# Queries computed turned, the last head's output stored by groups, and the halves of the attention's output added on VectorE, in a streaming encoder step

## The chip, the cores and the metric

One core of a Trainium2 chip runs the whole program. The metric is the device time of one execution in microseconds (us), compared by the median of several executions.

## What is computed

One step of an encoder with two layers over 1024 prompt frames and 8 running streams of 16 frames each; together they are nine tiles of 128 tokens, of width 1024, with 16 heads of 64. The first layer uses forgetting attention over projected queries, keys and values and the streams' caches. After its feed-forward network the result is normalised and projected once to a shared K/V; the second layer uses band attention over it with its own queries. Cut to what matters:

```python
q, k, v, lf = fox_project(rms_norm(h, g_attn[0]), w_a_in[0], b_a_f[0])
h = h + merge_heads(fox_attention(q, k, v, lf)) @ w_a_out[0]
h = h + swiglu(rms_norm(h, g_ffn[0]), w_gate_up[0], w_down[0])
kb, vb = shared_kv(h, g_kv, w_kv)
q = split_heads(rms_norm(h, g_attn[1]) @ w_b_q[0])
h = h + merge_heads(band_attention(q, kb, vb, rel_bias[0])) @ w_b_out[0]
h = h + swiglu(rms_norm(h, g_ffn[1]), w_gate_up[1], w_down[1])
y = rms_norm(h, g_final)
```

## The kernel before

**Stages.** The program runs one block after another: `dense_block` "qkv" (L227), `attention_block` "fox" (L815), `out_ffn_block` "ffn0" (L1443, the output projection and then the network), then `dense_block` "band_in", `attention_block` "band" and `out_ffn_block` "ffn1", which also makes the final norm, and a last empty block in which SP waits for two stores (`kept`). In the trace a name's prefix tells the block, as `qkvw_acc`, `band_inw_acc`, `ffn_bank`. Each block has one program per engine. Every DMA is issued by SP, in the order of SP's program: an issue that waits holds up all that follow it. The residual `h` stays in SBUF.

**Numbers in two parts.** Every operand of a large product is split into a high and a low part, and `product` (L212 to L217) makes three matmuls: high by high (L215), high by low (L216), low by high (L217). ACT writes high parts, VectorE (DVE) low parts.

**The dense blocks** go through chunks of 512 output columns: "vqqkkv" in the first, "vkkqqv" in the second (v values, q queries, k keys). A chunk is nine token tiles of 24 matmuls of 512 columns, with the tokens as the stationary operand, into three rotating accumulators `acc`. `empty` copies a tile to `stage` (ACT); values and keys are stored from there. A tile of a query or key chunk is then turned: four 128x128 transposes on PE into `kt` (`turn_tile`, L355), high part `th` (ACT), low part `tl` (DVE), and stored by heads (`turned_stores`, eight DMAs, L442) one tile later. Beside each of the first eight tiles of a key chunk a tile of the streams' cached keys (256 KB) is loaded into one of two buffers `craw` (L488), turned by PE (L386), split and stored (L485). The raw weights of the next chunk (`wraw`, 2 MB) are loaded by one DMA near the beginning of a chunk, once the present ones are split.

**The end of an attention.** A head's output is made in five groups of query tiles; DVE copies each group from PSUM to `att` (L1241), and `store_head` (L1017) stores a head when all five are there, by two DMAs (the two halves `u`, to be added later; L1020). Before the last head's store SP issues the second half of the projection's weights, `next_w[1]` (2 MB, L1040). At the end SP waits until all stores have landed (L1043). Every engine passes to the next block together.

**The output projection.** SP loads each tile's two halves of the attention's output (`fetch`, L1779, two DMAs of 512 KB, four buffers `att_raw`). DVE inverts the softmax sums; GpSimd (POOL) spreads them into rows (L1922) and adds the two halves (`sums_spread`, L1928); PE turns the rows; DVE scales (`att_scale`, L2157), ACT makes the high part and DVE the low (`att_low`, L2164). Meanwhile DVE makes the low parts of the projection's weights (`out_low`, L2149), of which `att_scale(0)` and `att_low(0)` stand among the first eight. `project` then makes 48 matmuls of 512 columns for each tile.

**The down projection** is the last stage of the network: 77 steps in seven products (a Strassen-like scheme), each of four or five token tiles of three matmuls (`down`, L2516). After a product's last step DVE adds each tile to the residual (L2333, L2349), ACT and POOL make the final norm's scale, and DVE writes the output row (L1422).

## Time and profile before

| | us |
|---|---|
| median of 3 executions (lowest to highest) | 3026.85 (3026.01 to 3027.43) |
| the profiled execution, and its span | 3022.7, 3021.0 |
| PE busy | 2879.4 (95%) |
| DVE busy | 1702.4 (56%) |
| ACT busy | 1202.8 (40%) |
| POOL busy | 928.5 (31%) |
| mean granted clock of PE | 0.982 |

The span is the time from the first to the last recorded instruction of the profiled execution. A busy share is a mean over stages with different limits, so what a stage's work is worth is read from that stage's rows. In a row of the timeline the first number is the start, the second the duration (several instructions of one kind in a run are one row, with their count behind the x), and in brackets stands the idle time ahead of it and what ended that. An SPq row is a DMA's issue on SP; its landing comes later.

### The profile page before, as it was taken

Reading aid. Unit: us, or ns where it says so; the run is one execution under the profiler, and the core shown is the slowest. Engines: PE = TensorE matmul, PEld = TensorE weight load, DVE = VectorE, ACT = ScalarE, POOL = GpSimd, SP = SyncE. Lnnn points to the kernel's source line nnn. Section 1 sums busy time; section 2 is a strip of 40 time slices with the busy share of each in tenths; the row PEclk is TensorE's granted clock in tenths of the full one; section 3 lists DMA queues with packets and bytes.
Section 4 is the critical chain, followed back from the end, with each engine's and each line's share of the span. In section 5 each row is a group of like instructions: output and inputs, shape, how many; then the busy total and the mean of one; then the engine's idle time right before and its main releaser. Section 6 shows DMA issues by size and latency. Waiting matters only on the chain. (4 is left out here: it accounts for less than half of the span.)

```text
span 3021.0 us, 48072 instructions
## 1 busy us (share of the span) xinstructions
PE 2879.4 (95%) x17652; PEld 2604.1 (86%) x17652; DVE 1702.4 (56%) x3238; ACT 1202.8 (40%) x2588; POOL 928.5 (31%) x1170
## 2 busy tenths in 40 slices
PE   8999999979899999999989999999799999999998
PEld 7777788868799999988878887888688999999886
DVE  3222178875656665557733212888566666555675
ACT  4222267752422322244433223777333222223443
POOL 1000088854345545400000000443344545442001
PEclk9999999989999999999999999999899999999999
DMA  4689677744565542265226986876432554325542
GB/s 146 168 224 247 185 264 240 261 146 127 182 203 168 181 126 74 79 225 175 85 77 191 249 212 188 302 252 214 145 112 72 181 168 162 90 66 178 183 129 108
DMA packets 479512, 512.42 MB, mean 170 GB/s; under 512 B 41216, under 2 KB 354592, under 8 KB 475056
## 3 DMA queue, kind: packets, MB, share of 16 engines
q1 hardware_dynamic: 479280, 509.36, 54.4%
q8 instruction: 142, 2.33, 0.3%
q14 instruction: 90, 0.74, 0.1%
HBM read 334.13 MB, written 188.87 MB: 173 GB/s over the span
## 5 line engine op out<-in xcount | busy, mean ns | idle before, releaser
L215 PE MATMUL ffn_bank<-ffn_x,ffn_w 128*128 128x320 f32 (+1 forms) x2464 | 734.9, 298 | 19.3 <-DVE ffn_p L2240 6.3
L217 PE MATMUL ffn_bank<-ffn_x,ffn_w 128*128 128x320 f32 (+1 forms) x2464 | 732.7, 297 | 0.0
L216 PE MATMUL ffn_bank<-ffn_x,ffn_w 128*128 128x320 f32 (+1 forms) x2464 | 732.6, 297 | 0.0
L215 PEld LDWEIGHTS ffn_bank<-ffn_x,ffn_w 128*128 128x128 f32 x2464 | 471.0, 191 | 21.9 <-issue 13.8
L216 PEld LDWEIGHTS ffn_bank<-ffn_x,ffn_w 128*128 128x128 f32 x2464 | 471.2, 191 | 0.1
L217 PEld LDWEIGHTS ffn_bank<-ffn_x,ffn_w 128*128 128x128 f32 x2464 | 471.0, 191 | 0.0
L215 PE MATMUL ffn_bank<-ffn_dw,ffn_dx 128*128 128x512 f32 x704 | 274.1, 389 | 2.5 <-DVE ffn_dx L2322 2.5
L216 PE MATMUL ffn_bank<-ffn_dw,ffn_dx 128*128 128x512 f32 x704 | 273.9, 389 | 0.0
L217 PE MATMUL ffn_bank<-ffn_dw,ffn_dx 128*128 128x512 f32 x704 | 273.9, 389 | 0.0
L2037 ACT ACTIVATE ffn_u<-ffn_u 128x256 f32<-128x256 f32 x88 | 39.2, 445 | 404.3 <-DVE ffn_u L2252 404.3
L1908 POOL TENSOR_TENSOR ffn_s<-ffn_s,ffn_p 128x256 f32<-128x256 f32 x88 | 88.4, 1005 | 351.5 <-DVE ffn_p L2249 351.5
L2219 DVE TENSOR_TENSOR ffn_w<-ffn_raw,ffn_w 128x512 fp32r<-128x512 f32 x132 | 123.2, 933 | 103.8 <-ACT ffn_w L2020 103.8
L215 PE MATMUL qkvw_acc<-qkvw_h,qkv_xh 128*128 128x512 f32 x432 | 174.1, 403 | 0.0
L215 PE MATMUL band_inw_acc<-band_inw_h,band_in_xh 128*128 128x512 f32 x432 | 172.8, 400 | 0.0
L217 PE MATMUL qkvw_acc<-qkvw_h,qkv_xl 128*128 128x512 f32 x432 | 170.1, 394 | 0.0
L216 PE MATMUL qkvw_acc<-qkvw_l,qkv_xh 128*128 128x512 f32 x432 | 169.9, 393 | 0.0
L217 PE MATMUL band_inw_acc<-band_inw_h,band_in_xl 128*128 128x512 f32 x432 | 169.2, 392 | 0.0
L216 PE MATMUL band_inw_acc<-band_inw_l,band_in_xh 128*128 128x512 f32 x432 | 168.5, 390 | 0.0
L215 PEld LDWEIGHTS ffn_bank<-ffn_dw,ffn_dx 128*128 128x128 f32 x704 | 132.1, 188 | 30.7 <-issue 3.3
L217 PEld LDWEIGHTS ffn_bank<-ffn_dw,ffn_dx 128*128 128x128 f32 x704 | 132.1, 188 | 27.4
L216 PEld LDWEIGHTS ffn_bank<-ffn_dw,ffn_dx 128*128 128x128 f32 x704 | 132.1, 188 | 27.3
L2219 DVE TENSOR_TENSOR ffn_w<-ffn_wr,ffn_w 128x512 fp32r<-128x512 f32 x132 | 108.8, 824 | 64.2 <-ACT ffn_w L2020 64.2
(278 smaller groups left out, 6462.0 us busy)
## 6 DMA issues: line engine op xcount, KB each, us to landing
ffn_raw<-in_w_gate_up SPq DMA_DIRECT2D x88, 512.0 KB, 6.0
ffn_tw<-in_w_down SPq DMA_DIRECT2D x88, 256.0 KB, 3.7
down_sums<-ffn_tw SPq DMA_DIRECT2D x88, 256.0 KB, 2.9
ffn_dr<-down_sums SPq DMA_DIRECT2D x88, 256.0 KB, 2.6
ffn_ar<-attn_turned SPq DMA_DIRECT2D x36, 512.0 KB, 5.4
fox_ks<-k_split SPq DMA_DIRECT2D x16, 1088.0 KB, 5.0
band_ks<-k_split SPq DMA_DIRECT2D x16, 1088.0 KB, 5.3
ffn_dr<-in_w_down SPq DMA_DIRECT2D x66, 256.0 KB, 3.1
```

The lines of the kernel that those rows point to most:

```text
L215: pe.matmul(out, xh, wh, start=first, stop=False, skip_group_check=joined)
L216: pe.matmul(out, xh, wl, start=False, stop=False, skip_group_check=joined)
L217: return pe.matmul(out, xl, wh, start=False, stop=last, skip_group_check=joined)
L1908: pool.tensor_tensor(out=s0[f % 2][:, cols], in0=s0[f % 2][:, cols], in1=p1[:, cols], op=ALU.mult).then_inc(hid0_done, 1)
L2037: act.activation(u2[:, cols], u2[:, cols], ACT.Silu).then_inc(s1_done, 1)
L2219: dve.tensor_tensor(ring(k, 1), src, f32(ring(k, 0)), ALU.subtract).then_inc(wl_ready, 1)
```

## The change

1. In a query chunk the weights are the stationary operand: 12 tiles (four of 128 features by three spans of 384 tokens) of 24 matmuls of 384 columns. The result is already turned. `query_high` (ACT) and `query_low` (DVE) read it from PSUM, and four DMAs a tile (`query_stores`) store it, each to both places where the halves need it. Only keys are still turned.
2. The next chunk's raw weights are loaded in four DMAs of 512 KB, ahead of tiles 1 to 4.
3. `store_last_head` stores the last head by its five groups. Once the first group (tiles 0 and 1) has landed, SP loads the first two tiles of the output projection (`OutStart.load`) into memory that is free by then, and then stores the other groups. Their landing is waited for in the next block.
4. In the output projection DVE adds the two halves, in `att_scale`. The sums are inverted in two parts, and `project` begins when the first half of a tile's low part is there.
5. The last four steps of the down projection are done tile by tile rather than step by step.
6. The last block is gone; the last `out_ffn_block` waits for the two stores.

```diff
@@ dense_block
+    def tiles_of(kind):
+        return NQ if kind == "q" else NT
...
+                    if kinds[n] == "q":
+                        feats, rows = slice(t // SPANS * P, (t // SPANS + 1) * P), slice(t % SPANS * SPAN, (t % SPANS + 1) * SPAN)
+                        last = product(pe, acc[:, t % 3, 0:SPAN], wh[:, c, feats], wl[:, c, feats],
+                                       xh[:, c, rows], xl[:, c, rows], c == 0, c == KC - 1)
...
+            def query_high(act, ck, t):
+                act.wait_ge(acc_ready, begun(ck.n) + t + 1)
+                wait_turned_slot(act, ck, t)
+                act.activation(th[:, t % NTS, 0:SPAN].bitcast(F32R), acc[:, t % 3, 0:SPAN], ACT.Copy, scale=SCALE
+                               ).then_inc(th_done, 1)
+
+            def query_low(dve, ck, t):
+                dve.wait_ge(th_done, ck.before["halves"][0] + t + 1)
+                dve.scalar_tensor_tensor(tl[:, t % NTS, 0:SPAN].bitcast(F32R), acc[:, t % 3, 0:SPAN], SCALE,
+                                         th[:, t % NTS, 0:SPAN], ALU.mult, ALU.subtract).then_inc(q_used, 1)
...
-                        if n + 1 < chunks:
-
-                            sp.wait_ge(wl_ready, KC * (n + 1))
-                            sp.dma_start(wraw[:], w_of(n + 1)).then_inc(raw_loaded, 16)
-                        for t in range(NT):
+                        for t in range(tiles_of(kind)):
+                            if n + 1 < chunks and 1 <= t <= PIECES:
+
+                                if t == 1:
+                                    sp.wait_ge(wl_ready, KC * (n + 1))
+                                part = slice((t - 1) * KC // PIECES, t * KC // PIECES)
+                                sp.dma_start(wraw[:, part, :], w_of(n + 1)[:, part, :]).then_inc(raw_loaded, 16)
@@ attention_block
+                def store_last_head():
+
+                    hd = HEADS - 1
+                    for x in range(GH):
+                        _, tiles, _ = GROUPS_OF[GH * hd + x]
+                        cols = slice(tiles[0] * P, (tiles[-1] + 1) * P)
+                        sp.wait_ge(o_done, GH * hd + x + 1)
+                        for u in range(2):
+                            sp.dma_start(out_d[u, hd * HD:(hd + 1) * HD, cols], att[hd % 2][u * HD:(u + 1) * HD, cols]
+                                         ).then_inc(then.late_stored if x else then.first_stored, 16)
+                        if x == 0:
...
+                            sp.wait_ge(then.first_stored, 32)
+                            then.load(sp)
...
-                    store_head(hd)
-                for b in range(2):
-                    sp.wait_ge(att_stored[b], 16 * HEADS)
+                    if hd < HEADS - 1:
+                        store_head(hd)
+                store_last_head()
@@ out_ffn_block
-                for n in range(RAW):
+                start.all_stored(sp)
+                for n in range(start.TILES, RAW):
                     fetch(n)
...
-                    x = att_raw[n % RAW]
-                    pool.wait_ge(att_in[n % RAW], 32 * (n // RAW + 1))
-                    for half_ in range(2):
-                        part = slice(4 * half_, 4 * half_ + 4)
-                        pool.tensor_tensor(out=x[:, 0, part], in0=x[:, 0, part], in1=x[:, 1, part], op=ALU.add
-                                           ).then_inc(added, 1)
...
+                    if turn_of[t] == 0:
+                        start.all_stored(act)
...
+                        dve.tensor_tensor(part, part, other, ALU.add).then_inc(added, 1)
...
-                dve.reciprocal(inv[:], sums[:]).then_inc(inv_ready, 1)
+                for part in (slice(0, 2), slice(2, NT)):
+                    dve.reciprocal(inv[:, part, :], sums[:, part, :]).then_inc(inv_ready, 1)
...
-                    pe.wait_ge(al_ready, 2 * n + 2)
+                    pe.wait_ge(al_ready, 2 * n + 1)
...
+                            if half_ == 0 and c == KC // 2:
+                                pe.wait_ge(al_ready, 2 * n + 2)
...
-                for x in range(STEPS):
-                    down(x)
+                for x in range(STEPS - BY_TILE):
+                    down(x, range(tiles_in(x)))
+                for j in range(tiles_in(STEPS - 1)):
+                    for x in range(STEPS - BY_TILE, STEPS):
+                        down(x, (j,))
@@ build
+    def query_stores(i, j, cols, high, low):
+
+
+        out = []
+        for dst, part in ((qh_d, high), (ql_d, low)):
+            for hh in range(2):
+                to = dst[i * 8 + 2 * j + hh].rearrange("(u r) n -> r u n", u=2)[:, :, cols]
+                src = None if part is None else part[hh * HD:(hh + 1) * HD].rearrange("r (o n) -> r o n", o=1)
+                out.append((to, src if src is None else src.to_broadcast([HD, 2, src.shape[2]])))
+        return out
```

How the order on SP stands at the end of the second attention, before the change. `attn_turned` is the attention's output in memory, `band_att` a head's output on the chip, `ffn_ar` a tile's raw halves in the next block:

```order
L1020 DMA attn_turned<-band_att_23348 64x1152 x2
L1020 DMA attn_turned<-band_att_23347 64x1152 x2
L1040 DMA second_w_23328<-in_w_b_out 128x8x512
L1020 DMA attn_turned<-band_att_23348 64x1152 x2
L988 UNCONDITIONAL_BRANCH
L1736 UNCONDITIONAL_BRANCH
L1779 DMA ffn_ar_28733<-attn_turned 128x8x128 x2
L1779 DMA ffn_ar_28734<-attn_turned 128x8x128 x2
```

And after it:

```order
L1118 DMA attn_turned<-band_att_23326 64x1152 x2
L1118 DMA attn_turned<-band_att_23325 64x1152 x2
L1138 DMA second_w_23306<-in_w_b_out 128x8x512
L1102 DMA attn_turned<-band_att_23326 64x256 x2
L875 DMA band_then_att_23304<-attn_turned 128x8x128 x2
L875 DMA band_then_att_23305<-attn_turned 128x8x128 x2
L1102 DMA attn_turned<-band_att_23326 64x256 x6
L1102 DMA attn_turned<-band_att_23326 64x128 x2
L1065 UNCONDITIONAL_BRANCH
L1837 UNCONDITIONAL_BRANCH
L1880 DMA ffn_ar_28732<-attn_turned 128x8x128 x2
```

The loads of the first two tiles moved from the next block to a place between the first group's store and the other eight stores; all of these stand behind the 2 MB of weights.

The order on DVE at the beginning of the output projection, before the change (`ffn_wol` are the low parts of the projection's weights, `ffn_ar` is scaled in place, `ffn_a` holds a tile's high and low parts):

```order
L2352 RECIPROCAL ffn_inv<-all_sums 128x144
L2149 TENSOR_TENSOR ffn_wol_28723<-second_out_w,ffn_woh_28725 128x512 x5
L2157 TENSOR_TENSOR ffn_ar_28733<-ffn_bank,ffn_ar_28733 128x512 x2
L2149 TENSOR_TENSOR ffn_wol_28723<-second_out_w,ffn_woh_28725 128x512 x2
L2164 TENSOR_TENSOR ffn_a_28736<-ffn_ar_28733,ffn_a_28736 128x512 x2
```

And after it:

```order
L2458 RECIPROCAL ffn_inv<-all_sums 128x32
L2458 RECIPROCAL ffn_inv<-all_sums 128x112
L2249 TENSOR_TENSOR ffn_wol_28722<-second_out_w,ffn_woh_28724 128x512 x5
L2259 TENSOR_TENSOR band_then_att_23304<-band_then_att_23304 128x512
L2262 TENSOR_TENSOR band_then_att_23304<-ffn_bank,band_then_att_23304 128x512
L2259 TENSOR_TENSOR band_then_att_23304<-band_then_att_23304 128x512
L2262 TENSOR_TENSOR band_then_att_23304<-ffn_bank,band_then_att_23304 128x512
L2249 TENSOR_TENSOR ffn_wol_28722<-second_out_w,ffn_woh_28724 128x512 x2
L2269 TENSOR_TENSOR ffn_a_28733<-band_then_att_23304,ffn_a_28733 128x512 x2
```

Two additions joined the two scalings, and the reciprocal became two instructions; the rest kept its order.

## Rows read from the trace of the kernel before

**Rows 1.** The page's part 1: busy us, share of the span, instructions of each engine.

```profile
PE 2879.4 (95%) x17652; PEld 2604.1 (86%) x17652; DVE 1702.4 (56%) x3238; ACT 1202.8 (40%) x2588; POOL 928.5 (31%) x1170
```

**Rows 2.** Stretches: us, busy us of each engine (instructions), PE's clock, DMA share, GB/s.

```profile
222.00:231.00 9.00, 9.00 (x34) 7.27 (x33) 0.69 (x1) 1.08 (x2) 0.00 (x0) 0.69 0.88 230
1718.00:1771.50 53.50, 53.50 (x257) 44.29 (x255) 12.07 (x19) 15.37 (x28) 0.00 (x0) 1.00 0.88 221
2142.30:2255.00 112.70, 112.68 (x546) 94.65 (x547) 69.05 (x75) 31.56 (x52) 45.01 (x41) 0.98 0.37 112
```

**Rows 3.** PE's timeline, a tile of a query chunk (start, us, instruction).

```profile
1765.57 0.48 PE L215 MATMUL band_inw_acc<-band_inw_h,band_in_xh 128*128 128x512 f32 x1
...
1767.74 0.39 PE L215 MATMUL band_inw_acc<-band_inw_h,band_in_xh 128*128 128x512 f32 x1
...
1770.46 0.39 PE L215 MATMUL band_inw_acc<-band_inw_h,band_in_xh 128*128 128x512 f32 x1
...
1771.51 0.48 PE L215 MATMUL band_inw_acc<-band_inw_h,band_in_xh 128*128 128x512 f32 x1
```

**Rows 4.** PE's timeline in the network: the first of twelve of 320 columns, and the next.

```profile
2404.83 0.31 PE L215 MATMUL ffn_bank<-ffn_x,ffn_w 128*128 128x320 f32 x1
...
2406.59 0.28 PE L215 MATMUL ffn_bank<-ffn_x,ffn_w 128*128 128x256 f32 x1
```

**Rows 5.** PE's timeline in the second attention: a matmul of 384 columns and the next.

```profile
2107.61 0.34 PE L1291 MATMUL band_score<-band_ks,band_q 128*128 128x384 f32 x1
2107.79 0.28 PE L1314 MATMUL band_op<-band_st,band_vs 128*128 128x256 f32 x1
```

**Rows 6.** Groups by line: turns of cached keys; busy, mean ns | idle before, its releaser.

```profile
L386 PE MATMUL qkvw_ct<-all_ident,qkvw_craw 128*128 128x128 f32 x64 | 10.4, 287 | 6.9 <-DMA qkvw_craw<-in_cache_a_k 6.7
...
L386 PE MATMUL band_inw_ct<-all_ident,band_inw_craw 128*128 128x128 f32 x64 | 9.8, 275 | 1.6 <-DMA band_inw_craw<-in_cache_b_k 1.6
```

**Rows 7.** SP's timeline in a key chunk: the loads of two successive cached tiles.

```profile
280.75 0.60 SPq L488 DMA_DIRECT2D qkvw_craw<-in_cache_a_k  x1
...
287.27 0.62 SPq L488 DMA_DIRECT2D qkvw_craw<-in_cache_a_k  x1
```

**Rows 8.** DMA issues from 201.2 to 202.5: engine, count, KB, us to landing.

```profile
qkvw_raw<-in_w_a_in SPq DMA_DIRECT2D x1, 2048.0 KB, 9.9
...
out<-qkvw_stage SPq DMA_DIRECT2D x1, 256.0 KB, 10.1
```

**Rows 9.** SP's timeline at the end of the second attention and the next block's start.

```profile
2111.07 0.71 SPq L1040 DMA_DIRECT2D second_w<-in_w_b_out  x1
2122.16 1.09 SPq L1020 DMA_DIRECT2D attn_turned<-band_att  x2
2127.18 4.14 SPq L1779 DMA_DIRECT2D ffn_ar<-attn_turned  x4
```

**Rows 10.** Waits of SP at the attention's end: us, times, us each.

```profile
SPq L1043 <- DMA attn_turned<-band_att: 2.9, 1, 2.9
```

**Rows 11.** DVE's timeline from the last head's first group into the output projection.

```profile
2114.33 0.42 DVE L1241 COPY band_att<-band_op 128x256 f32<-128x256 f32 x1
...
2128.18 3.87 DVE L2149 TENSOR_TENSOR ffn_wol<-second_out_w,ffn_woh 128x512 fp32r<-128x512 f32 x5
...
2139.04 3.20 DVE L2164 TENSOR_TENSOR ffn_a<-ffn_ar,ffn_a 128x512 fp32r<-128x512 f32 x2
...
2195.16 1.29 DVE L2164 TENSOR_TENSOR ffn_a<-ffn_ar,ffn_a 128x512 fp32r<-128x512 f32 x2 [0.48 <-ACT ffn_a L1972]
```

**Rows 12.** PE's timeline: the last matmul of the program.

```profile
3005.57 0.39 PE L217 MATMUL ffn_bank<-ffn_dw,ffn_dx 128*128 128x512 f32 x1
```

**Rows 13.** DVE's timeline in the tail: the last step's operand, last residual, last output row.

```profile
2993.32 0.90 DVE L2322 TENSOR_TENSOR ffn_dx<-ffn_hxb,ffn_dx 128x576 fp32r<-128x576 f32 x2 [2.50 <-ACT ffn_dx L2056]
...
3011.32 0.68 DVE L2333 TENSOR_TENSOR all_h<-ffn_bank,all_h 128x512 f32<-128x512 f32 x1
...
3014.14 1.28 DVE L1422 SCALAR_TENSOR_TENSOR ffn_y<-all_h,ffn_rs,ffn_g_last 128x1024 f32<-128x1024 f32 x1 [0.74 <-POOL ffn_rs L1412]
```

More of the change, by code:

```diff
@@ L1479, in out_ffn_block @@
     WS, XS = 8, 4
+    BY_TILE = XS
     G1, G2 = (6, 7, 0, 2), (1, 3, 5, 4)
@@ L1566, in out_ffn_block @@
         raw_at = at[0]
-        att_raw = [take(f"ar{i}", [P, 2, KC, P], place=raw_at + 8 * KC * P * i) for i in range(RAW)]
+        att_raw = start.raw + [take(f"ar{i}", [P, 2, KC, P], place=raw_at + 8 * KC * P * i)
+                               for i in range(start.TILES, RAW)]
+        assert raw_at == start.AT
         att = [take(f"a{i}", [P, 2, KC, P], F32R) for i in range(RAW)]
@@ L2153, in att_scale @@
                     for half_ in range(2):
-                        part = att_raw[n % RAW][:, 0, 4 * half_:4 * half_ + 4, :]
+                        part, other = (att_raw[n % RAW][:, u, 4 * half_:4 * half_ + 4, :] for u in range(2))
+                        if half_ == 0 and n < start.TILES:
+                            dve.wait_ge(start.att_in[n], 32)
+                        elif half_ == 0:
+                            dve.wait_ge(att_in[n % RAW], 32 * (n // RAW + (n % RAW >= start.TILES)))
+                        dve.tensor_tensor(part, part, other, ALU.add).then_inc(added, 1)
                         dve.wait_ge(added, 2 * n + half_ + 1)
```

212 lines of the change are left out of this document (129 added, 83 removed).

## The prediction

> **What bounds the kernel now.** I read the page's totals first: TensorE (PE) is busy 95% of the span [rows 1]. So removed matmul time counts in full, and other work counts only where PE waits. Next I read the table of stretches by engine [rows 2], to tell a stage where PE never stops (a query chunk: 53.50 us busy of 53.50) from one with a low clock. Then PE's timeline for the pitch of each matmul width [rows 3 to 5]; the groups by line for what PE waited on in the dense blocks [rows 6]; and the issue times on SP [rows 7, 9], since one queue issues every load and store in program order. The ends of the attentions and of the program are read as chains [rows 9 to 13].
>
> **Query chunks (four).** A tile of 128 tokens now takes 1771.51 − 1765.57 = 5.94 us [rows 3]. Its 24 matmuls of 512 columns run at (1770.46 − 1767.74)/12 = 0.2267 us each, 5.44 together, so the four turns cost 0.50. A chunk is 9 × 5.94 = 53.5, and PE is its bound [rows 2]. The change makes it 12 × 24 = 288 matmuls of 384 columns and no turns. No 384-column stream stands in the trace in the dense form. The FFN's 320 columns run at (2406.59 − 2404.83)/12 = 0.1467 [rows 4]; on the straight line through 320 and 512, 384 columns take 0.1733. Twelve tiles are 49.9, so a chunk saves 3.55, four save **14.2**: 18.0 of turns go, 3.8 comes back because 288 matmuls pay more per-matmul overhead than 216. Bounds: the only 384-column matmul there is, in the attention, is followed after 0.18 by another shape [rows 5]: 51.8 a chunk, −6.5 in all; 0.170 would give −18.0. I take the line, since both its ends are streams of the same form.
>
> The line's slope, (0.2267 − 0.1467)/192 = 0.417 ns a column, leaves 0.2267 − 0.2133 = 13 ns a matmul beside its columns; that is the overhead meant. The Trainium skill (TensorE: Matmul & The Clock Gate, section Back-to-back issue gap) gives N/2.4 + 2.5 ns for a warm matmul alone: 215.8 ns at 512 and 162.5 at 384. By it the 72 extra matmuls would cost 0.2 a chunk instead of 0.96 and the total would be some 3 us lower; the trace's stream has 226.7, 11 ns above the rule, and the measurement decides.
>
> ACT and DVE now read the 384 columns from PSUM. Three accumulators give them over 8 us for a tile while PE needs 4.16 for one; ACT is busy 15.37 of the 53.50 now and DVE 12.07 [rows 2], so they are hidden. SP issues four stores a tile where it issued eight: at the key chunk's 6.52/10 = 0.65 a DMA [rows 7], 2.6 us in 4.16: hidden too.
>
> **Key chunks (four).** PE waited 6.7 us for the cached keys in the first dense block and 1.6 in the second [rows 6]. A late load has a reason in the rows: the next weights (2 MB) were issued at the chunk's start and landed after 9.9 us, and a store of 256 KB issued behind them landed only after 10.1 [rows 8], as if the queue were served in order. The longest stop was followed by 9 us at a granted clock of 0.69 [rows 2], between the levels of 1.2 and 2.4 GHz; at full clock the same work takes 6.2, so 2.8 was lost there. Loads of 512 KB at tiles 1 to 4 leave gaps that the keys can pass through. I count 6.7 + 1.6 + 2.8 = 11.1 as removable and leave 1.6 standing, since the second block shows that much even in its better order: **−9.5**. Bounds: −11.1; and +7.8, if SP, whose ten DMAs take 6.52 us for a tile [rows 7], sets the pace and the three further issues of each of four chunks fall on the path (12 × 0.65).
>
> **The two starts of the output projection.** Now the second attention's last head is copied as a whole and stored by two DMAs issued from 2122.16 to 2123.25; its landing is waited for 2.9 us, to 2126.15, and the next block's first load is issued at 2127.18 [rows 9, 10], 1.03 for the change of block. The first product comes at 2142.30 (with it the third stretch of rows 2 begins), 15.1 later. After the change, the first group is copied at 2114.33 + 0.42 = 2114.75 [rows 11], but its store stands behind 2 MB of projection weights issued at 2111.07 [rows 9]. By the 9.9 and 10.1 above it lands about 2121.3. SP waits for this; behind it on SP are four loads (4.14 now in the next block [rows 9]) and eight small stores at 1.09/2 = 0.55 (4.4). The last group is copied before that, so SP ends the block: 2121.3 + 4.1 + 4.4 + 1.0 = 2130.8, which is 3.7 **later**. Inside the block the tiles are there already. DVE's chain to the first product is then 0.2 of reciprocal, 3.87 of five low parts [rows 11], two additions and two scalings at 1.29/2 = 0.65 (2.6), two more low parts (1.5) and the first half of the tile's low part (0.65): 8.9, and I add 0.9 for ACT's high part and the handing on: 9.8 instead of 15.1. Net −1.6 a start, **−3.2** for both. That price of 0.65 is DVE's where GpSimd is quiet; beside GpSimd's additions the same two took 3.20 [rows 11], and those additions are gone. Bounds: −10.6 if the block starts no later, +7.4 if it starts 3.7 later and gains nothing inside.
>
> If the new small stores did not overlap, each would hold the next up for a landing, 2.9 [rows 10]: eight would take 23.2 instead of 4.4, at both starts +37.6. But the two stores of the last head were issued 0.55 apart while a landing took 2.9 [rows 9, 10]: they overlap, so I price the issue. A rule speaks against the splitting: the Trainium skill (DMA: Bandwidth & Descriptors, section Rules for kernel authors) says that transfers under 64 KB pay mostly overhead and should be joined, and its section on the anatomy of one DMA puts the fixed part near 2.0 us. The new stores are of 64 and 32 KB. By its figure, paid one after the other, eight would cost 16, at both starts +23, and the total would be an estimated 3018; the overlap that the rows show says no to it.
>
> For the rest of the projection DVE takes 18 additions over, 18 × 0.65 = 11.7 on top of 69.05 busy of 112.70 [rows 2]; 81 stays under PE's 112.68, and GpSimd loses more than that. PE hides it: 0.
>
> **The tail.** The last matmul is issued at 3005.57 and done at 3005.96 [rows 12]. DVE then adds the last residual only at 3011.32 and the last output row ends at 3014.14 + 1.28 = 3015.42 [rows 13], 4.10 further: the five tiles become ready within one step, and DVE needs 0.68 + 1.28 for each. By tile, four steps of three matmuls make a tile every 12 × 0.2267 = 2.72 us, above DVE's 1.96, so only the last tile's 4.10 stands behind the last matmul: 3010.06 instead of 3015.42, **−5.3** (bounds −5.3 and 0). The price: PE needs the last step's operand 3 × 0.68 = 2.04 us into the last four steps, which start near 3005.96 − 13.6 = 2992.4, so at 2994.4; it is ready at 2993.32 + 0.90 = 2994.2 [rows 13]. Nearly even, **+0.4** for the two FFNs (0 to 2.7). The empty last block: **−0.5** (0 to −1.0, a change of block as above).
>
> **Sum.** −14.2 − 9.5 − 3.2 − 5.3 + 0.4 − 0.5 = −32.3. The profiled execution was 3022.7 us, its span 3021.0; it would become 2990.4. It lies 4.15 below the median of three, 3026.85; on the median the forecast is **2994.6**. A measurement of this kernel can tell about 0.2%, 6 us, from no change.
>
> **The rivals.**
> A, *the first store isn't held up.* If the 64 KB pass the weights, SP is through before the last group is copied and the block starts when it did: the starts give −10.6, total 2987.2. For: several engines carry the queue. Against: the 256 KB that landed with the weights [rows 8]. 15%.
> B, *SP sets the pace in the key chunks.* Ten issues already take 6.52 a tile, as long as PE's work for it; with four weight loads on top the waits stay, and −9.5 becomes 0 (up to +7.8): 3004.1, up to 3012. For: rows 7. Against: the longest wait came with the 2 MB in the queue. 18%.
> C, *slower: the query stores become the bound.* Each reads its source twice and is 64 × 2 × 384. If such a store held SP as long as the block's loads, 4.14/4 = 1.04, four would take 4.16 and just reach PE's tile; at 1.55 they take 6.2, 2.0 above it, 48 tiles: +98, total 3093. It decides above 1.04 a store, and the whole change is lost from about 1.21 (0.68 × 48 = 32.3). For: SP's queue is the only one. Against: pieces of 1536 bytes where now they are of 512, half as many stores, and SP's 0.65 in a stretch as full. 4%.
> D, *the small stores pay one after the other*, +37.6 as worked out above: 3032, no gain left. For: their size. Against: the overlap in rows 9 and 10. 2%.
> In 3% more, several terms at their poor ends (query −6.5, keys and starts near 0) leave the time within 0.2%.
>
> **How the numbers follow.** The forecast has 58%. The range reaches from A with the query chunks' better end (2987.2 − 3.8 = 2983) to B with part of its further issues (3009); outside are C, D, the 3% and the worse end of B. Faster by over 0.2%: forecast, A and B, 0.91; within: D and the 3%, 0.05; slower: C, 0.04.
>
> **What would show it.** Query tiles: 288 matmuls of 384 a chunk at 0.173 and no turns; a pitch of 0.18 or more, or PE waiting for an accumulator, shows it wrong. Key chunks: idle before the cached keys' turns near 1.6 in all; 8 or more means B. Starts: SP's wait for the first store ending about 6 us after its copy, the block's first load some 3.7 later than now, the first product 9.8 after it; a wait of 3 means A. Tail: 4.1 us from the last matmul to the last output row. Wrong altogether if SP or a store's landing ends PE's waits in the query chunks.

## The result, and the profile after

The changed kernel takes 3009.51 us (median of four, 3005.78 to 3011.01) beside 3026.43 for the kernel before on the same chip: a ratio of 0.9947, 95% interval 0.993 to 0.9964. A second set gave 0.9944 (0.9931 to 0.9958). It is faster, by half of what was forecast: 17 us and not 32; the time lies 0.5 us above the range. The profiled execution took 3005.78 us, its span is 3003.9 (3021.0 before).

Where the 17.1 us of span went is read from the moments at which PE begins a stage. The last two columns are for the stage that ends at that moment: its change, and the prediction's terms shared out over the stages:

| PE begins | before | changed | earlier by | change of the stage ending here | forecast for it |
|---|---|---|---|---|---|
| first dense block | 15.97 | 16.05 | −0.1 | | |
| first attention | 369.55 | 358.04 | 11.5 | −11.6 | −15.8 |
| first output projection | 668.38 | 658.05 | 10.3 | +1.2 | −1.6 |
| first network | 777.63 | 768.54 | 9.1 | +1.2 | 0 |
| its down projection | 1294.15 | 1289.27 | 4.9 | +4.2 | 0 |
| second dense block | 1546.83 | 1541.96 | 4.9 | 0.0 | +0.2 |
| second attention | 1877.79 | 1866.16 | 11.6 | −6.8 | −7.9 |
| second output projection | 2142.29 | 2131.69 | 10.6 | +1.0 | −1.6 |
| last matmul | 3005.57 | 2994.49 | 11.1 | −0.5 | +0.2 |
| end of the span | 3021.0 | 3003.9 | 17.1 | −6.0 | −5.8 |

The page's part 1 of the changed kernel, as [rows 1]: PE's work fell by 11 us, and its share stayed.

```profile
PE 2868.1 (95%) x17796; PEld 2628.3 (87%) x17796; DVE 1719.1 (57%) x3288; ACT 1187.5 (40%) x2564; POOL 870.6 (29%) x1134
```

**Query chunks.** PE's timeline in the last query chunk: 36 matmuls of 384 columns between these rows, 6.24/36 = 0.1733 each, the forecast's pitch to the digit [rows 3, 4]. The two query chunks of the second block take 100.4 us (1713.51 to 1813.91) where they took 106.8.

```profile
1764.51 0.33 PE L215 MATMUL band_inw_acc<-band_in_xh,band_inw_h 128*128 128x384 f32 x1
...
1770.75 0.33 PE L215 MATMUL band_inw_acc<-band_in_xh,band_inw_h 128*128 128x384 f32 x1
```

**Key chunks.** The groups by line for the turns of cached keys, as [rows 6]: PE still waits 4.2 us in the first block and 1.7 in the second (6.7 and 1.6 before).

```profile
L435 PE MATMUL qkvw_ct<-all_ident,qkvw_craw 128*128 128x128 f32 x64 | 10.1, 280 | 4.2 <-DMA qkvw_craw<-in_cache_a_k 4.2
...
L435 PE MATMUL band_inw_ct<-all_ident,band_inw_craw 128*128 128x128 f32 x64 | 9.7, 275 | 1.7 <-DMA band_inw_craw<-in_cache_b_k 1.7
```

SP's timeline in the second key chunk, as [rows 7]: the loads of cached tiles, 6.52 us apart before, are 7.81 and 7.38 apart now. Between them SP issues without a pause, eleven DMAs for each tile instead of ten: a piece of the weights came in.

```profile
266.22 0.61 SPq L539 DMA_DIRECT2D qkvw_craw<-in_cache_a_k  x1
...
274.03 0.62 SPq L539 DMA_DIRECT2D qkvw_craw<-in_cache_a_k  x1
274.69 0.45 SPq L519 DMA_DIRECT2D qkvw_raw<-in_w_a_in  x1
...
281.41 0.61 SPq L539 DMA_DIRECT2D qkvw_craw<-in_cache_a_k  x1
```

**The starts.** SP's timeline at the end of the second attention, as [rows 9]: weights, first group's store, the early loads, eight stores, and the next block's first load.

```profile
2098.48 0.70 SPq L1138 DMA_DIRECT2D second_w<-in_w_b_out  x1
2102.18 1.09 SPq L1102 DMA_DIRECT2D attn_turned<-band_att  x2
2109.39 4.13 SPq L875 DMA_DIRECT2D band_then_att<-attn_turned  x4
2113.57 6.22 SPq L1102 DMA_DIRECT2D attn_turned<-band_att  x8
2121.11 2.19 SPq L1880 DMA_DIRECT2D ffn_ar<-attn_turned  x2
```

SP's wait for the first group's landing (us, times, us each):

```profile
SPq L1112 <- DMA attn_turned<-band_att: 5.9, 1, 5.9
```

DVE's timeline across the change of block, as [rows 11]: from the end of the last copy (2109.55) to the reciprocal DVE stands idle 11.55 us, 5.08 before. The stretch view below shows every engine idle there, while the DMAs are 0.86 busy.

```profile
2109.13 0.42 DVE L1335 TENSOR_REDUCE band_att<-band_op 128x128 f32<-128x256 f32 x1 [0.55 <-PE band_op L1414]
2121.10 1.06 DVE L2458 RECIPROCAL ffn_inv<-all_sums 128x32 f32<-128x32 f32 x2 [11.55 <-PEq L88]
2122.08 5.10 DVE L2249 TENSOR_TENSOR ffn_wol<-second_out_w,ffn_woh 128x512 fp32r<-128x512 f32 x5
2127.11 0.68 DVE L2259 TENSOR_TENSOR band_then_att<-band_then_att 128x512 f32<-128x512 f32 x1
```

The first product follows at 2131.69, 10.59 us after the reciprocal (15.08 before). From the last copy to the first product it is 22.1 us instead of 20.2: what the block gained inside, it lost ahead of itself.

Stretches of the changed kernel (columns as [rows 2]): the first key chunk's beginning, the idle change of block, and 23.2 us at the first network's beginning.

```profile
188.00:248.00 60.00, 58.04 (x291) 47.85 (x290) 17.58 (x27) 19.44 (x35) 0.00 (x0) 1.00 0.85 234
2109.60:2121.10 11.50, 0.00 (x0) 0.00 (x0) 0.00 (x0) 0.02 (x1) 0.00 (x0) 0.56 0.86 222
788.80:812.00 23.20, 19.12 (x100) 18.62 (x101) 19.12 (x21) 9.72 (x13) 8.81 (x6) 0.75 0.58 224
```

The 23.2 us that answer to it in the kernel before:

```profile
797.30:820.50 23.20, 18.83 (x117) 17.80 (x118) 18.80 (x22) 10.88 (x16) 8.81 (x7) 0.93 0.58 225
```

PE is busy as long, but at a granted clock of 0.75 instead of 0.93 it makes 100 matmuls instead of 117: about 0.18 × 19 = 3.4 us of the 4.2 lost there.

The clock also tells of the 1.2 us lost in the first output projection. After the stage's first product it stays at the lower of its two levels (a granted share of 0.50, 1.2 GHz) for 2.93 us in the kernel before and for 5.63 in the changed one:

```profile
668.38:671.31 2.93, 2.93 (x7) 2.35 (x8) 2.93 (x2) 0.00 (x0) 2.76 (x2) 0.50 0.00 0
658.05:663.68 5.63, 5.63 (x13) 4.46 (x14) 5.56 (x10) 4.20 (x8) 0.00 (x0) 0.50 0.01 1
```

Half of the difference, 1.35 us, is what this costs. In all fourteen profiles, at both starts, the output projection takes 107.7 us (107.65 to 107.79) and half of the time for which the clock stays low after its first product.

**The tail.** PE's last matmul, as [rows 12]:

```profile
2994.49 0.39 PE L217 MATMUL ffn_bank<-ffn_dw,ffn_dx 128*128 128x512 f32 x1
```

DVE's timeline behind it, as [rows 13]: the last residual 0.04 us after the matmul's end (2994.88), the last output row done at 2999.03, 4.15 after it; 9.46 before.

```profile
2994.92 0.69 DVE L2438 TENSOR_TENSOR all_h<-ffn_bank,all_h 128x512 f32<-128x512 f32 x1 [0.84 <-PE ffn_bank L217]
...
2997.74 1.29 DVE L1520 SCALAR_TENSOR_TENSOR ffn_y<-all_h,ffn_rs,ffn_g_last 128x1024 f32<-128x1024 f32 x1 [0.93 <-POOL ffn_rs L1510]
```

### The profile page after: what moved, and what is told of

Its sections match the earlier page's. It is cut to its first block and busy times, and to the rows that moved or that the text cites. A ratio compares the mean times of both kernels' runs of the same rounds, so it can differ in the third digit from the quotient of the medians.

```text
span 3003.9 us, 48237 instructions
## 1 busy us (share of the span) xinstructions
PE 2868.1 (95%) x17796; PEld 2628.3 (87%) x17796; DVE 1719.1 (57%) x3288; ACT 1187.5 (40%) x2564; POOL 870.6 (29%) x1134
## 5 line engine op out<-in xcount | busy, mean ns | idle before, releaser
L215 PEld LDWEIGHTS ffn_bank<-ffn_x,ffn_w 128*128 128x128 f32 x2464 | 471.9, 191 | 23.9 <-issue 15.7
L1325 DVE CUSTOM_DVE_ANT_0 fox_pr<-fox_score,fox_bias 128x1024 f32<-128x1024 f32 (+7 forms) x128 | 95.8, 748 | 53.3 <-POOL fox_bias L1186 49.1
L1223 POOL TENSOR_SCALAR_AFFINE_SELECT band_toe<-band_toe 128x64 f32<-128x64 f32 x32 | 6.9, 239 | 409.9 <-POOLq L88 288.5
L2421 DVE TENSOR_TENSOR ffn_dw<-ffn_dr,ffn_dw 128x512 fp32r<-128x512 f32 x154 | 105.5, 685 | 24.1 <-ACT ffn_dw L2141 24.1
L2156 ACT ACTIVATE ffn_dx<-ffn_hxa 128x576 fp32r<-128x576 f32 (+2 forms) x142 | 68.7, 516 | 127.4 <-PE ffn_bank L217 127.4
L215 PE MATMUL ffn_bank<-ffn_woh,ffn_a 128*128 128x512 f32 x288 | 115.5, 401 | 1.4 <-DVE ffn_a L2269 1.4
L1278 ACT ACTIVATE fox_pr<-fox_pr,fox_mneg 128x1024 f32<-128x1024 f32 (+5 forms) x144 | 107.3, 745 | 21.3 <-DVE fox_mneg L1325 19.9
```

The source lines that it names most:

```text
L215: pe.matmul(out, xh, wh, start=first, stop=False, skip_group_check=joined)
L1223: last = pool.affine_select(out=toe[b][:, cols], in_=toe[b][:, cols], compare_op=ALU.is_ge, fill=NEG, base=base, pattern=[[0, HD]], channe ...
L1278: act.activation(ring(pr, n), ring(pr, n), ACT.Exp, bias=mneg[:, s:s + 1], scale=-1.0, accum_out=sums[:, i, hd:hd + 1]).then_inc(exp_done, 1)
L1325: dve.tensor_tensor_reduce(out=out, in0=scores, in1=b, scale=-1.0, scalar=BIG, op0=ALU.add, op1=ALU.min, accum_out=mneg[:, s:s + 1]).then_ ...
L2156: last = act.activation(xs[s % XS][:, 0, cols], src, ACT.Copy)
L2421: dve.tensor_tensor(ws[s % WS][:, 1, :], weight_source(s), f32(ws[s % WS][:, 0, :]), ALU.subtract).then_inc(dwl_ready, 1)
```

## The experiments

All are edits of the changed kernel. Ratios are to the kernel before on the same chip.

### The late groups of the last head in one pair of stores

```diff
-                    for x in range(GH):
+                    for x in range(2):
...
-                        cols = slice(tiles[0] * P, (tiles[-1] + 1) * P)
-                        sp.wait_ge(o_done, GH * hd + x + 1)
+                        cols = slice(2 * P, NT * P) if x else slice(0, 2 * P)
+                        sp.wait_ge(o_done, GH * (hd + 1) if x else GH * hd + 1)
```

> The changed kernel, but the last head's groups 2 to 5 are stored together by two DMAs once all are copied, instead of eight. Theory S (SP's issues stand on the path at the attention's end: eight stores took 6.2 us there while all engines had been idle since the last copy): SP needs 1.1 instead of 6.2 us, so each next block starts about 5 us earlier, the first product of each output projection comes 5 us earlier, total about 3009.5 - 10 = 2999. Rival L (what counts is the landing of the loads or stores behind 2 MB of weights, so that the next block then waits for them instead): the first products move by under 1 us each, total 3008 to 3010.

Measured: 0.9908 (0.9892 to 0.9925). From last copy to first product it is now 16.9 us at the first attention and 17.8 at the second (21.1 and 22.1 in the changed kernel): 4.2 and 4.3 less, all of it ahead of the block, whose reciprocal begins 6.3 and 7.25 us after the last copy; inside it stays at 10.6. SP's timeline at the second attention's end:

```profile
2096.28 1.09 SPq L1102 DMA_DIRECT2D attn_turned<-band_att  x2
2103.06 4.15 SPq L875 DMA_DIRECT2D band_then_att<-attn_turned  x4
2107.25 2.38 SPq L1102 DMA_DIRECT2D attn_turned<-band_att  x2
```

The two larger stores took 2.38 where 1.1 was expected and eight took 6.22: SP's issues were on the path, as theory S says, and rival L falls. The four loads are too: SP is still issuing them when the last copy ends, at 2103.64.

### The old order at the attention's end, the additions kept on VectorE

```diff
-                    for x in range(GH):
...
+                    sp.wait_ge(o_done, GH * HEADS)
+                    for u in range(2):
+                        sp.dma_start(out_d[u, hd * HD:(hd + 1) * HD, :], att[hd % 2][u * HD:(u + 1) * HD, :]
+                                     ).then_inc(then.first_stored, 16)
...
+                    sp.wait_ge(then.first_stored, 32)
...
-                start.all_stored(sp)
+                start.load(sp)
                 for n in range(start.TILES, RAW):
```

> The changed kernel, but the last head is stored whole by two DMAs after its last group, its landing is waited for, and the first two tiles are loaded in the next block, as before the change; the additions stay on VectorE. Theory S (the eight stores and four loads on SP hold up the block): the next block starts 5 us after the last copy instead of 11.5, and since the first tile lands while VectorE makes its five low parts, the first product still comes 10.5 to 12 us after the block's start: 5 to 6 us less at each start, total 10 to 12 us below the changed kernel. Rival (the early loads are what brought the first product from 15.1 to 10.6 after the block's start): it goes back to about 15 us, total within 4 us of the changed kernel.

Measured: 0.9887 (0.987 to 0.9903). Last copy to first product: 15.7 and 16.5 us, 5.4 and 5.6 less than in the changed kernel. DVE's timeline at the second start:

```profile
2110.51 1.06 DVE L2448 RECIPROCAL ffn_inv<-all_sums 128x32 f32<-128x32 f32 x2 [5.09 <-PEq L88]
2111.49 5.11 DVE L2239 TENSOR_TENSOR ffn_wol<-second_out_w,ffn_woh 128x512 fp32r<-128x512 f32 x5
2117.35 0.69 DVE L2249 TENSOR_TENSOR band_then_att<-band_then_att 128x512 f32<-128x512 f32 x1 [0.75 <-DMA band_then_att<-attn_turned]
```

The block begins 5.09 us after the last copy, and with the tile loaded only now DVE waits 0.75 us for it: the first product comes 11.44 after the reciprocal (10.61 at the first attention, 10.59 in the changed kernel). So the early load saves 0 to 0.8 us in the block and costs about 6 ahead of it. Theory S holds; the rival falls.

### The additions on GpSimd again

```diff
+                    x = att_raw[n % RAW]
...
+                        pool.tensor_tensor(out=x[:, 0, part], in0=x[:, 0, part], in1=x[:, 1, part], op=ALU.add
+                                           ).then_inc(added, 1)
...
-                        dve.tensor_tensor(part, part, other, ALU.add).then_inc(added, 1)
```

> The changed kernel, but GpSimd adds the two halves again. If VectorE's additions brought the first product nearer: from 10.6 to 13 us or more after the block's start, total 5 to 9 us above the changed kernel. If the early loads did it alone: within 1 us of 10.6, total within 3 us. If VectorE's additions cost PE something later in the output projection, that stage (109.3 us before, 110.5 in the changed kernel) gets shorter by 1 us or more.

Measured: 0.9956 (0.9941 to 0.997), the span 6 to 8 us longer than in the two profiles of the changed kernel. The first product comes 14.53 us after the reciprocal at both starts, 3.9 later. DVE's timeline:

```profile
2125.57 7.48 DVE L2258 TENSOR_TENSOR ffn_wol<-second_out_w,ffn_woh 128x512 fp32r<-128x512 f32 x5
...
2137.31 2.36 DVE L2273 TENSOR_TENSOR ffn_a<-band_then_att,ffn_a 128x512 fp32r<-128x512 f32 x2
```

GpSimd's timeline beside it:

```profile
2126.01 3.39 POOL L2035 TENSOR_TENSOR band_then_att<-band_then_att 128x512 f32<-128x512 f32 x2
...
2130.81 3.37 POOL L2035 TENSOR_TENSOR band_then_att<-band_then_att 128x512 f32<-128x512 f32 x2
```

Here the tiles are there early, and the start is as slow as before: nearly all that the block gained inside (3.9 of 4.2 to 4.5 us) comes from moving the additions. The five low parts stretch from 3.87 [rows 11] to 7.48 while GpSimd adds (5.10 in the changed kernel). The first output projection after its first product takes 110.0 us (110.5 in the changed kernel), 107.7 in both without the half of the low clock's time, so the additions on DVE cost PE nothing there.

### The weights issued after the first store and the early loads (late groups joined)

```diff
                             then.load(sp)
+                            sp.wait_ge(vl_done, VP * HEADS)
+                            sp.wait_ge(pv_done, values_through(HEADS - 2))
+                            sp.dma_start(next_w[1][0][:], next_w[1][1]).then_inc(next_w[1][2], 16)
...
-                        sp.dma_start(next_w[1][0][:], next_w[1][1]).then_inc(next_w[1][2], 16)
```

> The changed kernel with the last head's groups 2 to 5 stored together by two DMAs, and with the 2 MB of projection weights issued after the first group's store and the two early tiles' loads instead of ahead of them. Theory of the prediction (the first group's store stands behind the weights in the queue): SP's wait for that store falls from 5.9 to about 3 us and the next block starts 3 to 5 us earlier than with the late groups joined alone, total 6 to 9 us below that kernel's ratio of 0.9908, 0.988 to 0.989. Rival A (small stores pass large loads, the wait is the landing itself): wait unchanged near 6 us, total within 3 us of it. Rival W (the weights come too late and the second half of the first tile's product waits for them): first product earlier, but PE stops for the weights in the first tile.

Measured: 0.9891 (0.9876 to 0.9906). SP's timeline at the second attention's end:

```profile
2096.81 1.08 SPq L1102 DMA_DIRECT2D attn_turned<-band_att  x2
2099.42 4.12 SPq L875 DMA_DIRECT2D band_then_att<-attn_turned  x4
2103.64 1.66 SPq L1116 DMA_DIRECT2D second_w<-in_w_b_out  x1
```

From the first store's issue to the first load it is 2.6 us, where it was 6.8 with the late groups joined alone; SP's wait is 1.3 (5.9 in the changed kernel):

```profile
SPq L1112 <- DMA attn_turned<-band_att: 1.3, 1, 1.3
```

The two stores of 64 KB land 2.0 us after their issue, behind the weights 6.2 (6.5 in the changed kernel). Against the kernel with the late groups joined alone nothing but the 2 MB ahead of the store was moved: the store had stood behind them, as the prediction had it, and rival A falls. The block begins 4.82 us after the last copy (7.25 with the late groups joined alone), the first product 10.6 after that, and PE doesn't stop for the weights, so W falls. At the first attention only 0.65 us is gained, and the two ratios' intervals overlap.

### The weights in one load, in key chunks and in all chunks

```diff
+                        if n + 1 < chunks and kind == "k":
+                            sp.wait_ge(wl_ready, KC * (n + 1))
+                            sp.dma_start(wraw[:], w_of(n + 1)).then_inc(raw_loaded, 16)
...
-                            if n + 1 < chunks and 1 <= t <= PIECES:
+                            if n + 1 < chunks and kind != "k" and 1 <= t <= PIECES:
```

> The changed kernel, but in key chunks the next weights are loaded by one DMA of 2 MB as before the change (four key chunks, three issues fewer in each). Theory S (SP's issues set the pace of the key chunks): 12 issues of 0.5 to 0.65 us fewer, the waits for cached keys shrink and the key chunks lose 6 us in all. Theory Q (small transfers stand in the queue behind the 2 MB, the step of the prediction): waits for cached keys go back to 6 to 8 us with a stop of over 3 us, total 2 to 7 us above the changed kernel's 3009.5.

Measured: 0.9943 (0.9928 to 0.9957). Both theories were wrong. The dense blocks take −11.2 and −6.5 us against the kernel before (−11.6 and −6.8 in the changed one), and the waits stay at 4.7 and 1.7:

```profile
L435 PE MATMUL qkvw_ct<-all_ident,qkvw_craw 128*128 128x128 f32 x64 | 10.0, 279 | 4.8 <-DMA qkvw_craw<-in_cache_a_k 4.7
```

> The changed kernel, but the next chunk's weights are loaded by one DMA of 2 MB at the chunk's start in all chunks, as before the change. Theory S2 (the key chunks gained because the query stores, 48 instead of 72 in a chunk, no longer run over into the first key chunk; the pieces do nothing): each dense block within 1 us of the changed kernel's, total within 3 us of it. Theory Q (the pieces let the cached keys' loads through): first dense block 4 us or more longer, waits for cached keys 6 us or more with a stop over 3 us.

With one load in all chunks (the same edit without the condition on the kind): 0.9935 (0.992 to 0.995), waits 4.0 and 2.6 us. One stop of 3.03 us came back, after the second key chunk's weights, and the clock fell to 0.50 behind it, as PE's timeline and the stretch from 272.30 show:

```profile
273.10 1.11 PE L435 MATMUL qkvw_ct<-all_ident,qkvw_craw 128*128 128x128 f32 x4 [3.03 <-DMA qkvw_craw<-in_cache_a_k]
272.30:279.13 6.83, 6.03 (x17) 4.88 (x17) 0.69 (x1) 0.60 (x1) 0.00 (x0) 0.50 0.94 248
```

The dense blocks gave −9.1 and −5.4. Profile by profile that is 2.4 and 1.4 us worse, between what the two theories said, but the ratio isn't worse. So the pieces are worth at most a few us, and the larger part of the first block's gain must have another source. SP's timeline shows it; in the kernel before, the first cached tile's load is issued 7.7 us after the first key chunk's first matmul (192.44):

```profile
198.85 1.30 SPq L442 DMA_DIRECT2D q_low<-qkvw_tl  x2
200.19 1.09 SPq L463 DMA_DIRECT2D qkvw_craw<-in_cache_a_k  x2
```

and the changed kernel, whose first key chunk begins at 186.28:

```profile
184.70 1.27 SPq L490 DMA_DIRECT2D q_low<-qkvw_tl  x2
186.01 1.22 SPq L512 DMA_DIRECT2D qkvw_craw<-in_cache_a_k  x2
```

With 72 query stores a chunk SP came to the keys 7.7 us late; with 48 it is on time. The first block's first key chunk takes 59.8 us instead of 64.4, its second 59.9 instead of 60.7. The second block's key chunks have no query chunk ahead of them, and gained 0.1 in all.

### Each query store split in two

```diff
-                to = dst[i * 8 + 2 * j + hh].rearrange("(u r) n -> r u n", u=2)[:, :, cols]
-                src = None if part is None else part[hh * HD:(hh + 1) * HD].rearrange("r (o n) -> r o n", o=1)
-                out.append((to, src if src is None else src.to_broadcast([HD, 2, src.shape[2]])))
+                for u in range(2):
+                    out.append((dst[i * 8 + 2 * j + hh, u * HD:(u + 1) * HD, cols],
+                                None if part is None else part[hh * HD:(hh + 1) * HD]))
```

> The changed kernel, but each query store is split into the two destinations it serves: eight DMAs of 96 KB a tile instead of four of 192 KB. Theory S (SP's issues, 0.63 us each): 8 x 0.63 = 5.0 us a tile against PE's 4.16, so the query chunks wait for free slots, about 0.9 us a tile after the first few: 8 to 10 us a chunk where the chunk is not held by other work, and the first key chunk starts with a backlog again; total 20 to 40 us above the changed kernel. Rival (bytes decide, the same bytes go through): total within 3 us.

Measured: 1.0106 (1.0092 to 1.012), 50 us slower than the changed kernel on the same chip (3055.7 and 3005.6), more than the 20 to 40 expected. SP's timeline in the first block's query chunks: eight issues take 5.3 us, 0.63 to 0.70 each though a store is half as large.

```profile
107.64 2.52 SPq L490 DMA_DIRECT2D q_high<-qkvw_th  x4
110.19 2.78 SPq L490 DMA_DIRECT2D q_low<-qkvw_tl  x4
```

The bytes are the same: the number of issues decides. The prediction's slower rival was a real mechanism, here by the number of the stores and not by the time of one: SP needs 5.3 us for a tile of 4.16 here, and 2.5 in the changed kernel's form. PE also waited, 8.0 us in the first block and 13.6 in the second, for the low parts of the next weights, whose pieces stand behind the stores on SP. And the first key chunk, which begins at 200.26, is met late again, by 12.3 us:

```profile
212.57 1.08 SPq L512 DMA_DIRECT2D qkvw_craw<-in_cache_a_k  x2
```

It takes 65.8 us, where it took 59.8 with SP on time: the source of the first block's gain, tried in the other direction.

### Key stores joined

The high and low parts of a key tile are laid side by side, and the scratch memory of the keys in an order in which one DMA can store both.

```diff
-            th = pw.sb("th", [P, NTS, WC])
-            tl = pw.sb("tl", [P, NTS, WC])
+            both = pw.sb("both", [P, NTS, 2 * WC])
...
+            heads = ks_d[i * 8 + 4 * hh:i * 8 + 4 * hh + 4].rearrange("j (w r) n -> r (j w) n", w=2)
+            out.append((heads[:, :, t * P:(t + 1) * P],
+                        None if src is None else src[hh * HD:(hh + 1) * HD, :].rearrange("r (m n) -> r m n", n=P)))
```

> The changed kernel, but high and low parts of a key tile lie beside each other, so that a turned tile is stored by two DMAs of twice the size instead of four, a cached tile likewise: six instead of ten DMAs beside a key tile, with the same bytes in the same pieces of 512 bytes. Theory S (the number of issues sets the pace in key chunks): SP needs about 4.5 us a tile against PE's 6.4, and the waits for cached keys (4.2 us in the first dense block, 1.5 in the second) fall under 1 us: total 4 to 6 us lower, 3004 to 3006. Rival B (the 16 DMA engines are full in these chunks, bytes and pieces set the pace): the issues get longer instead, waits stay at 4 to 6 us, total unchanged.

Measured: 0.9909 (0.9894 to 0.9924). The waits are gone altogether, in both blocks; the stretch that answers to the changed kernel's 188 to 248:

```profile
188.00:248.00 60.00, 60.00 (x304) 50.31 (x304) 16.96 (x27) 18.71 (x34) 0.00 (x0) 1.00 0.88 253
```

The first dense block takes 17.8 us less than before (11.6 in the changed kernel), the second 9.2 (6.8). The gain is larger than the 4 to 6 us expected. The issues did get longer: in the first block a joined store of a cached tile holds SP for 1.17 us on the average (up to 2.0), of a new key tile for 0.70. But six of them, seven with a piece of the weights, fit, and the same bytes go through faster (253 GB/s, 234 in the changed kernel): S is right, and B only in that the DMAs are near their limit too.

### By step again

```diff
-    BY_TILE = XS
+    BY_TILE = 0
```

> The changed kernel, but the down projection's last four steps are done by step again. If doing them by tile is what shortened the tail: from the last matmul to the last output row 9.5 instead of about 4 us, total 5 to 6 us above 3009.5. If doing them by tile costs a stall of PE as large as it saves: the last matmul comes earlier by that, total within 2 us.

Measured: 0.9956 (0.9941 to 0.9971). From the end of the last matmul (2988.25) to the last output row (2997.72) it is 9.47 us again, 5.3 more than with tiles:

```profile
2996.44 1.28 DVE L1520 SCALAR_TENSOR_TENSOR ffn_y<-all_h,ffn_rs,ffn_g_last 128x1024 f32<-128x1024 f32 x1 [0.74 <-POOL ffn_rs L1510]
```

Of the 6.0 us that the end of the program gained, 0.7 is left, which is put down to the empty block. PE's last matmul comes 0.6 us earlier over the two networks. The interval overlaps the changed kernel's, so the 5 us are the profile's word.

### The changed kernel again, and two versions put together

> The changed kernel itself, beside the next ones on the same chip. All theories: ratio to the kernel before 0.993 to 0.996. It also shows which stages differ between two profiles of one kernel: theory C (half-clock spells of PE after each idle stretch fall differently from run to run) expects the way from the first output projection to the first down projection to differ from the first profile by 1 to 4 us, and the dense blocks, starts and tail by under 2.

Measured: 0.9944. Its profile agrees with the first in the first dense block (−11.6) and in the first network's low clock (0.75 for 23.3 us from 788.70); the second dense block gave −5.1 and the second start cost 3.0, so the shifts of single stages repeat within 2 us. From the first output projection to the first down projection the two profiles take 631.2 us each: theory C's 1 to 4 us did not come.

> The changed kernel with key stores joined, groups 2 to 5 stored together, and the projection's weights issued after the early loads. The single effects added: key chunks 6 to 8 us less, two starts 11 to 12 us less: ratio 0.993 to 0.996 of the changed kernel becomes 0.986 to 0.988. If the gains cover one another, not below 0.989.

> The changed kernel with key stores joined and the old order at the attentions' ends (whole head stored at the end, first tiles loaded in the next block), additions on VectorE. The single effects added: 6 to 8 us less in the key chunks, 11 us less at the two starts: ratio 0.986 to 0.988, the same as with the weights issued late. If the early loads are worth anything once the queue is free, this one is 2 us or more above that kernel.

Measured: 0.9873 (0.9859 to 0.9886) and **0.9866** (0.9853 to 0.988), 2982.0 us beside 3022.7 before and 3005.6 for the changed kernel on the same chip. The two can't be told apart, so no worth of the early loads shows even with a free queue; the second is simpler and the best version found. The single gains add up. Its clock in the first network's beginning is that of the kernel before:

```profile
777.00:800.00 23.00, 18.32 (x114) 17.33 (x115) 18.89 (x22) 10.67 (x15) 8.34 (x7) 0.93 0.57 223
```

## Why the prediction was half right

The query chunks and the tail came nearly as forecast. The key chunks, the starts and the stages behind the first start did not, by 4.0, 5.4 and 5.4 us.

**Query chunks, −14.2.** Right in mechanism and price: 0.1733 a matmul, no turns, nothing waiting. The profile gives −5.9 and −6.4 in the chunks themselves, so −12.3. Some 1.1 more came in the chunks behind them, where the turn of a block's last query tile used to fall: the second block's last value chunk is 0.6 shorter, and in the kernel before a turn of 0.6 us stands in the first key chunk. That makes about −13.4.

**Key chunks, −9.5.** About −5.5 came, all but 0.1 in the first block, and 0.5 of it is that turn. The 2.8 us of low clock did come back: no stop in the key chunks is longer than 1.5 us now (3.4 before), and the clock stays at 1.00. The waits stayed: 5.9 us in all, where the prediction left 1.6 of 8.3 standing. The step that failed is the reason: "Loads of 512 KB at tiles 1 to 4 leave gaps that the keys can pass through". The queue does hold small transfers behind 2 MB (the weights issued late showed it), but this is not what set these waits: with one load instead of four they are 6.4 and 6.6 us in all, and no ratio changed. SP's pace did it: with the issues joined the waits were 0. That is rival B's cause. I had given it 18% and read 6.52 us against PE's 6.4 as near enough; and I had not seen that SP entered the first key chunk 7.7 us late, which the rows of SP before it show. The part of the gain that came, came through the fewer query stores.

**The starts, −3.2.** +2.2 by the stages' beginnings. The steps that failed are two terms, the block's later beginning and the gain inside it. The order of events was right: the store behind the weights, the loads and stores on SP, the later block. Mis-sized were, at the second start, the wait to the first load (7.2 from the copy and not 6.5), the eight stores (6.2 and not 4.4), the change of block (1.3 and not 1.0): the block came 2.9 later than forecast. Inside, 10.59 and not 9.8: both reciprocals stand ahead of the low parts (1.06 and not 0.2), and these took 5.10 and not 3.87, while the 0.9 added for ACT and the handing on was 0.14 and the two further low parts were shorter. And the sentence "Inside the block the tiles are there already" gave the gain to the wrong part: with the additions on GpSimd it was 14.53 although the tiles were there, with the tiles loaded late 10.6 to 11.4. Rivals A and D fall: the store was held up, and the eight stores took 6.2 us and not 23.

The rule against small stores was right in direction: joined, they gave 4 us at each start. The Trainium skill (DMA: Bandwidth & Descriptors, Rules for kernel authors) puts the border at 64 KB; here joining stores of 128 KB into 256 KB (key stores joined) gained as much, since what it saved was SP's issues. The 2.0 us that the prediction took from the Trainium skill (DMA: Bandwidth & Descriptors, Anatomy of one DMA — SWDGE (gpsimd) path) is given there for DMAs issued by GpSimd, and these stores are issued by SP; no term of the sum rests on it.

**After the first start, 0.** +5.4 to the down projection: 1.2 in the output projection, from the clock that came back later, and 4.2 in the network, some 3.4 of it from a granted clock of 0.75 where it was 0.93 for the same work. The step that failed is a term put at nothing: I had counted the change in stages and assumed that the stages behind keep their clock. Of the seven profiles of kernels that make the first start as the changed one does, six show 0.74 or 0.75 in these 23 us and one (the weights in one load in all chunks) 0.93; the seven others, the kernel before among them, show 0.93, with starts that are shorter and one that is longer (24.8 us). The whole network takes 517.8 to 521.1 us with this start and 516.1 to 519.4 with the others, 2 us more on the average, so the 4.2 of this pair of profiles is a high value. The stops of PE ahead of the low clock are nearly the same (2.82 and 3.26 us, 2.83 and 2.98 in the kernel before). So a loss goes with this start, but not simply with its length; why the clock falls there isn't shown by any run, and stays open.

**The tail, −5.3; by tile, +0.4; the last block, −0.5.** −5.3, +0.6 and −0.7.

## What to carry to other kernels

Where one queue issues every DMA, count its issues per tile beside the bound engine's time for that tile, stage by stage, including what it still owes from the stage before: here four issues more or fewer a tile were worth 10 to 50 us, at the same bytes. A load that is made early is paid for if its issue stands on the path at a change of block; look at who is the last to arrive there before giving it more to do. And when a change has two parts for one gap, undo each by itself: one part had nearly all of the gain, the other hardly more than a price.

## What was not expected of the hardware

DVE's five subtractions at the block's start took 3.87 us in the kernel before, where one copy of GpSimd runs beside them, 5.10 in the changed kernel beside three copies, and 7.48 with the additions on GpSimd, which then works the whole time. GpSimd's timeline in the kernel before and in the changed one:

```profile
2128.33 1.37 POOL L1922 COPY ffn_rows<-ffn_inv 128x1024 f32<-128x1024 f32 x1 [28.27 <-DVE ffn_inv L2352]
```

```profile
2121.52 2.48 POOL L2026 COPY ffn_rows<-ffn_inv 128x1024 f32<-128x1024 f32 x2 [34.13 <-DVE ffn_inv L2458]
2124.72 1.32 POOL L2026 COPY ffn_rows<-ffn_inv 128x1024 f32<-128x1024 f32 x1 [0.72 <-PE ffn_bank L2570]
```

A subtraction takes 0.68 us by itself and up to 1.76 beside GpSimd. Taken one by one, each of the nine that begin while GpSimd is at an instruction, in these three profiles, ends 0.54 or 0.55 us after that instruction's end, as if nearly all of its work had waited for it. The Trainium skill (SBUF — State Buffer, SBUF: two separate sides) says that DVE instructions with two SBUF inputs and GpSimd share a port pair that one of them holds for a whole instruction while the other stands still; these rows agree with it.

An issue on SP took 0.63 us for a store of 96 KB and 0.65 for one of 128 KB, so here it had a price by the piece rather than by the byte, as long as the DMAs kept up. With the key stores joined (DMAs 0.88 busy in the stretch) issues of 256 KB took up to 2.0.
